# Later projections over whole weight rows with four result banks side by side

### What is the reference?

```python
def peer_ffn(h, w_q, sub_keys, u, v):            # blocks of 128 tokens
    def one_block(xb):
        q = (xb @ w_q).reshape(BLOCK, PEER_HEADS, 2, PEER_HALF)
        s = jnp.einsum('thcd,hcnd->thcn', q, sub_keys)
        top_s, top_i = lax.top_k(s, PEER_TOPK)
        cand_s = top_s[:, :, 0, :, None] + top_s[:, :, 1, None, :]
        cand_i = top_i[:, :, 0, :, None] * PEER_N_KEYS + top_i[:, :, 1, None, :]
        best_s, best_j = lax.top_k(cand_s.reshape(BLOCK, PEER_HEADS, -1), PEER_TOPK)
        eidx = jnp.take_along_axis(cand_i.reshape(BLOCK, PEER_HEADS, -1), best_j, axis=-1)
        g = jax.nn.softmax(best_s, axis=-1)
        ue, ve = u[eidx], v[eidx]                 # 8 x 16 rows of 2048 float32 each, per token
        act = jax.nn.gelu(jnp.einsum('thkd,td->thk', ue, xb), approximate=False)
        return jnp.einsum('thk,thkd->td', g * act, ve)

def odd_mixer(x, positions, norm_g, w_in, g_qa, w_uq, w_out):
    cq, k, v, ik, iw = jnp.split(rms_norm(x, norm_g) @ w_in, IN1_SPLITS, axis=-1)   # 848 columns
    uq = rms_norm(cq, g_qa) @ w_uq                # 512 -> 2048 + 1024 columns
    ...                                           # rotary, top-64 key selection, attention
    return x + o @ w_out                          # 2048 x 2048
# layer 0: x = x + even_mixer(x); x = x + peer_ffn(norm(x)); layer 1: the same with odd_mixer
```

### What does the change do?

From the second output projection of layer 0 on, a weight tile holds one whole row block: 128 partitions with one row of 8 KB each (2048 columns), in place of four row blocks of 512 columns. (`w_in1` comes as tiles of two rows of 848 columns, `w_uq1` as tiles of 2048 columns and then of two rows of 1024.) TensorE accumulates into four banks at once over the 16 tiles, and the result is complete only after the last tile. VectorE adds an output projection in one instruction of 2048 columns in place of four of 512. The queries are formed with tokens on the partitions (64 matmuls of 512 columns in place of 256 of 128), copied by ScalarE, and turned by 16 transposes. The first query projection of layer 0 stays as it was. VectorE's pieces are put at other, mostly earlier places, and TensorE shares the weighted sum in phases 3 and 5 from slot 40 on in place of slot 60.

```diff
-TRANSPOSES = [("h0", 0, 8), ("qk0", 0, 6), ("keys0", 0, 4), ("h1", 0, 4), ("h1", 1, 4)] + [
-    (name, b, n) for b in (0, 1) for name, n in (("h2", 4), ("cq", 1), ("qk1", 7), ("keys1", 4), ("h3", 4))]
-
-
-
-LARGE = [("in0_qkv", 0, 6, 3), ("in0_conv", 0, 12, 0), ("out0", 0, 8, 4)]
-SMALL = [("wq0", 0, 16, 4), ("out0", 1, 16, 4), ("wq0", 1, 16, 4)] + [
-    (name, b, tiles, chunks) for b in (0, 1)
-    for name, tiles, chunks in (("in1", 8, 2), ("uq", 6, 6), ("out1", 16, 4), ("wq1", 16, 4))]
+TRANSPOSES = [("h0", 0, 8), ("qk0", 0, 6), ("keys0", 0, 4), ("h1", 0, 4), ("h1", 1, 4), ("q0", 1, 4)] + [
+    (name, b, n) for b in (0, 1) for name, n in (("h2", 4), ("cq", 1), ("qk1", 7), ("keys1", 4), ("h3", 4), ("q1", 4))]
+
+
+
+
+LARGE = [("in0_qkv", 0, 6, 3, 3, 0), ("in0_conv", 0, 12, 0, 0, 0), ("out0", 0, 8, 4, 0, 4)]
+SMALL = [("wq0", 0, 16, 4, 4, 0), ("out0", 1, 16, 1, 0, 1), ("wq0", 1, 16, 1, 4, 0)] + [
+    (name, b, *row) for b in (0, 1)
+    for name, *row in (("in1", 8, 1, 2, 0), ("uq", 6, 2, 6, 0), ("out1", 16, 1, 0, 1), ("wq1", 16, 1, 4, 0))]
...
-SHARED = {1: 4, 3: 60, 5: 60}
+SHARED = {1: 4, 3: 40, 5: 40}
...
-            load_quarters("out0", 1, w_out0, tiles_l0)
-            load_quarters("wq0", 1, peer_wq0, tiles_l0)
+
+            def load_rows(name, b, w, rows):
+
+                w = w.rearrange("(k p) n -> k p n", p=P)
+                n0 = tiles_before(name, b)
+                for k in range(KT_):
+                    slot = (n0 + k) % WSLOTS
+                    sp.wait_ge(s_used, n0 + k + 1)
+                    sp.dma_start(rows[slot], w[k]).then_inc(s_loaded[slot], 16)
+
+            load_rows("out0", 1, w_out0, rows_l0)
+            load_rows("wq0", 1, peer_wq0, rows_l0)
...
-                w = w_in1.rearrange("(q k p) n -> q p k n", q=4, p=P)
-                for c, width in enumerate((CH, IN1_COLS - CH)):
-                    for q in range(4):
-                        sp.wait_ge(s_used, n + 1)
-                        sp.dma_start(tiles_l1[n % WSLOTS][:, :, 0:width], w[q][:, :, c * CH:c * CH + width]
-                                     ).then_inc(s_loaded[n % WSLOTS], 16)
-                        n += 1
+                w = w_in1.rearrange("(q k p) n -> q p k n", k=2, p=P)
+                for q in range(8):
+                    sp.wait_ge(s_used, n + 1)
+                    sp.dma_start(rows_l1[n % WSLOTS][:, 0:2 * IN1_COLS].rearrange("p (k n) -> p k n", k=2), w[q]
+                                 ).then_inc(s_loaded[n % WSLOTS], 16)
+                    n += 1
                 load_gain(4 + 2 * b)
...
-                w = w_uq1.rearrange("(k p) n -> p k n", p=P)
-                for c in range(6):
+                w = w_uq1.rearrange("(k p) n -> k p n", p=P)
+                for k in range(4):
                     sp.wait_ge(s_used, n + 1)
-                    sp.dma_start(tiles_l1[n % WSLOTS], w[:, :, c * CH:(c + 1) * CH]).then_inc(s_loaded[n % WSLOTS], 16)
+                    sp.dma_start(rows_l1[n % WSLOTS], w[k][:, 0:D]).then_inc(s_loaded[n % WSLOTS], 16)
                     n += 1
-                load_quarters("out1", b, w_out1, tiles_l1)
+                w = w_uq1.rearrange("(q k p) n -> q p k n", k=2, p=P)
+                for q in range(2):
+                    sp.wait_ge(s_used, n + 1)
+                    sp.dma_start(rows_l1[n % WSLOTS].rearrange("p (k n) -> p k n", k=2), w[q][:, :, D:D + 1024]
+                                 ).then_inc(s_loaded[n % WSLOTS], 16)
+                    n += 1
+                load_rows("out1", b, w_out1, rows_l1)
...
-                load_quarters("wq1", b, peer_wq1, tiles_l1)
+                load_rows("wq1", b, peer_wq1, rows_l1)
...
+            def copy_all_queries(layer, b):
+
+                act.wait_ge(chunk_done, chunk_before(f"wq{layer}", b) + 1)
+                for c in range(4):
+                    nc.scalar.copy(Q1[:, c * CH:(c + 1) * CH], bank(c)).then_inc(chunk_copied, 1)
+                copy_transposes(f"q{layer}", b)
...
-                copy_queries("wq1", b)
-                diagonals(3 + 2 * b, SHARED[3 + 2 * b], 112)
+                copy_all_queries(1, b)
+                diagonals(3 + 2 * b, SHARED[3 + 2 * b], 104)
                 gate_exp(1, b)
-                diagonals(3 + 2 * b, 112, SLOTS)
+                diagonals(3 + 2 * b, 104, SLOTS)
...
-            def small_loop(name, b, tiles, lhs, tokens, drained, d0):
-
-                n0, m0 = tiles_before(name, b), chunk_before(name, b)
-                with pe.Fori(0, 2) as i:
-                    for c in range(2):
-                        pe.wait_ge(drained, i * 2 + (d0 + c - 1))
-                        for t in range(4):
-                            n = n0 + 4 * c + t
-                            pe.wait_ge(s_loaded[n % WSLOTS], i * 32 + 16 * (n // WSLOTS + 1))
-                            chunk_tile(m0 + c, tiles[n % WSLOTS], lhs, 4 * t, KT_, tokens=tokens).then_inc(s_used, 1)
-                        chunk_ends(s_used, i * 8 + (WSLOTS + n0 + 4 * c + 4))
+            def whole_rows(name, b, rows, lhs, bank0=4):
+
+                n = tiles_before(name, b)
+                for k in range(KT_):
+                    pe.wait_ge(s_loaded[n % WSLOTS], 16 * (n // WSLOTS + 1))
+                    for c in range(4):
+                        last = nc.tensor.matmul(bank(bank0 + c), lhs[:, k, :], rows[n % WSLOTS][:, c * CH:(c + 1) * CH],
+                                                start=(k == 0), stop=(k == KT_ - 1))
+                    last.then_inc(s_used, 1)
+                    n += 1
+                chunk_ends(s_used, WSLOTS + n)
+
+            def all_queries(layer, b, rows):
+
+                whole_rows(f"wq{layer}", b, rows, HT1, 0)
+                n0, c0 = tr_before(f"q{layer}", b), copied_before(f"wq{layer}", b)
+                for n, (srcs, dst) in enumerate(transposes(f"q{layer}", b)):
+                    pe.wait_ge(chunk_copied, c0 + n + 1)
+                    for i, t in enumerate(srcs):
+                        last = nc.tensor.transpose(ps[:, n * 512 + i * P:n * 512 + (i + 1) * P], t, ident[:, :])
+                    last.then_inc(tr_done, 1)
+                pe.wait_ge(tr_copied, n0 + 4)
...
-            small_loop("out0", 1, tiles_l0, MTB[:, 1, :, :], None, chunk_added, added_before("out0", 1))
-            pe.wait_ge(chunk_added, added_before("out0", 1) + 4)
+            whole_rows("out0", 1, rows_l0, MTB[:, 1, :, :])
+            pe.wait_ge(chunk_added, added_after("out0", 1))
             pe.wait_ge(h_ready, norm_before(3))
+            pe.wait_ge(part_read, 4)
             transpose_stage("h1", 1)
-            small_loop("wq0", 1, tiles_l0, HT1, P, chunk_copied, copied_before("wq0", 1))
-            pe.wait_ge(chunk_copied, copied_before("wq0", 1) + 4)
+            all_queries(0, 1, rows_l0)
...
-                small_loop("out1", b, tiles_l1, MT1, None, chunk_added, added_before("out1", b))
+                whole_rows("out1", b, rows_l1, MT1)
...
             def out_pieces(layer, b):
 
-                m0 = chunk_before(f"out{layer}", b)
-                for c in range(4):
-                    dve.wait_ge(chunk_done, m0 + c + 1)
-                    cols = X[:, b, c * CH:(c + 1) * CH]
-                    V.tensor_tensor(cols, bank(4 * ((m0 + c) % 2)), cols, ALU.add).then_inc(chunk_added, 1)
-                    yield
-                dve.wait_ge(chunk_added, added_before(f"out{layer}", b) + 4)
+                dve.wait_ge(chunk_done, chunk_before(f"out{layer}", b) + 1)
+                V.tensor_tensor(X[:, b, :], bank(4, 4), X[:, b, :], ALU.add).then_inc(chunk_added, 1)
+                yield
+                dve.wait_ge(chunk_added, added_after(f"out{layer}", b))
                 norm(4 + 2 * b if layer else 2)
                 yield
                 yield from route(layer, b)
@@ -1286,15 +1339,15 @@
 
 
 
-            MIX_AT = (0, 6, 11, 12) + tuple(range(14, 26)) + (30,)
-            OUT_AT = (1, 3, 5, 6) + tuple(range(15, 21)) + (22, 23, 24, 25, 26, 28, 29)
+            MIX_AT = (0, 4, 7, 8) + tuple(range(10, 22)) + (30,)
+            OUT_AT = (0, 9, 10, 12, 13, 15, 16, 18, 19, 21, 22, 24, 25, 27)
             def first_pieces():
                 for c in range(1, 4):
                     yield from first_route(c)
                 yield from out_pieces(0, 1)
 
             pieces = first_pieces()
-            expert_dots(0, 0, 0, paced(pieces, tuple(range(9)) + (12, 14, 16, 18, 19), finish=False))
+            expert_dots(0, 0, 0, paced(pieces, tuple(range(9)) + (11, 12), finish=False))
             expert_sum(0, 1, paced(pieces, range(0, 26, 2)))
```

More of the change, by code:

```diff
@@ L91, in copied_before, with added_after @@
 def copied_before(name, b=0):
-    return sum(row[3] for row in ahead(LARGE + SMALL, name, b) if not row[0].startswith("out"))
+    return sum(row[4] for row in ahead(LARGE + SMALL, name, b))
 def added_before(name, b=0):
-    return 2 + sum(row[3] for row in ahead(LARGE + SMALL, name, b) if row[0].startswith("out"))
```

(92 more changed lines are left out.)

### What does the profiler show before the change?

How to read it: one execution, slowest core, us unless ns; L and a number is a source line. 1 busy time by engine, 2 the same in 40 slices (tenths; PEclk the granted TensorE clock), 3 DMA queues, 4 the chain that set the end, 5 groups by cost and what they waited for, 6 DMA issues and landing times.

```text
span 3457.2 us, 19454 instructions
## 1 busy us (share of the span) xinstructions
PE 1676.8 (49%) x5652; PEld 984.6 (28%) x5652; DVE 2482.5 (72%) x2786; ACT 275.0 (8%) x621; POOL 1652.7 (48%) x1042
## 2 busy tenths in 40 slices
PE   7999845454777543144558744145458730000000
PEld 3686642154322221121353221132155210000000
DVE  1021299675767487997647777998584889999998
ACT  1111100000111100000001100010001110000000
POOL 0011147467566463683525566578552543333332
PEclk9999977777999966567779966557778975555555
DMA  6344699999899999999998999899998999999997
GB/s 224 120 146 162 216 413 412 413 413 410 336 421 421 417 416 413 381 404 413 406 387 344 420 415 413 357 373 411 400 399 327 421 422 422 422 422 422 422 422 325
DMA packets 255062, 1288.24 MB, mean 373 GB/s; under 512 B 22784, under 2 KB 26880, under 8 KB 122496
## 3 DMA queue, kind: packets, MB, share of 16 engines
q0 software_dynamic: 147728, 1074.86, 75.5%
q1 hardware_dynamic: 107248, 212.37, 16.7%
HBM read 1285.05 MB, written 2.10 MB: 372 GB/s over the span
## 4 chain that ended last, share of the span: by engine, by line
DMA 39%; PE 21%; DVE 16%; issue 15%; POOL 6%; ACT 1%; DVEq 0%; POOLq 0%; SPq 0%; PEldq 0%; ACTq 0%
DVE ps L1100 9%; DMA ring<-in_peer_v,eidx 8%; PE ps L661 8%; DMA HT<-in_peer_wq 7%; POOL ring L452 6%; DMA HT<-in_w_out 5%; PE ps L677 4%; PE ps L657 4%; DMA MT<-in_w_out 4%; DMA PR<-in_w_out 4%; PE ps L778 3%; DMA PR<-in_w_uq 3%; DMA MT<-in_w_uq 3%; DMA PR<-in_peer_wq 2%; DMA MT<-in_peer_wq 2%
## 5 line engine op out<-in xcount | busy, mean ns | idle before, releaser
L452 POOL DMA_INDIRECT ring<-in_peer_u,eidx x512 | 877.7, 1714 | 707.2 <-DVE dots L1091 498.0
L452 POOL DMA_INDIRECT ring<-in_peer_v,eidx x512 | 743.2, 1452 | 775.3 <-DVE X L1100 280.5
L1091 DVE CUSTOM_DVE_ANT_0 kdup<-ring,H 128x2048 bf16<-128x2048 f32 x384 | 880.0, 2292 | 149.2 <-DMA ring<-in_peer_u,eidx 141.8
L1100 DVE SCALAR_TENSOR_TENSOR X<-ring,wgt,X 128x1024 f32<-128x1024 f32 (+1 forms) x384 | 625.5, 1629 | 230.0 <-DMA ring<-in_peer_v,eidx 223.9
L1100 DVE SCALAR_TENSOR_TENSOR ps<-ring,wgt,ps 128x2048 f32<-128x2048 f32 x128 | 301.5, 2355 | 20.3 <-DVE ps L1100 6.0
L1091 DVE CUSTOM_DVE_ANT_0 kdup<-ring,ps 128x2048 bf16<-128x2048 f32 x128 | 292.8, 2287 | 18.0 <-DMA ring<-in_peer_u,eidx 9.7
L778 PE MATMUL ps<-ring,KT 128*128 128x512 f32 x528 | 255.2, 610 | 74.7 <-ACT KT L537 33.4
L778 PE MATMUL ps<-ring,A 128*128 128x512 f32 x512 | 249.4, 613 | 69.5 <-ACT A L537 32.9
L661 PE MATMUL ps<-PR,MT 128*128 128x512 f32 x240 | 164.3, 850 | 171.9 <-DMA PR<-in_w_out 101.2
L657 PE MATMUL ps<-HT,PR 128*128 128x128 f32 x1024 | 157.6, 328 | 96.2 <-DMA PR<-in_peer_wq 93.2
L657 PEld LDWEIGHTS ps<-HT,PR 128*128 128x128 f32 x1024 | 153.5, 242 | 100.6 <-DMA PR<-in_peer_wq 91.6
(11 more groups left out here) (192 smaller groups left out, 1570.9 us busy)
## 6 DMA issues: line engine op xcount, KB each, us to landing
ring<-in_w_in SPq DMA_DIRECT2D x18, 2048.0 KB, 9.1
PR<-in_peer_wq SPq DMA_DIRECT2D x32, 1024.0 KB, 30.4
PR<-in_w_out SPq DMA_DIRECT2D x24, 1024.0 KB, 41.0
ring<-in_w_out SPq DMA_DIRECT2D x8, 2048.0 KB, 8.1
A<-in_peer_wq SPq DMA_DIRECT2D x16, 1024.0 KB, 35.1
A<-in_w_out SPq DMA_DIRECT2D x12, 1024.0 KB, 41.1
HT<-in_peer_wq SPq DMA_DIRECT2D x8, 1024.0 KB, 40.4
ring<-in_peer_u,eidx POOLq DMA_INDIRECT x512, 17.1
```

The lines of the kernel that those rows point to most:

```text
L452: pool.indirect_dma_start(ring[:, n % RING, :], None, table, bass.IndirectOffsetOnAxis(eidx[:, b, n:n + 1], 0)).then_inc(landed[n % RING], 16)
L1091: V.tensor_tensor_reduce(out=junk, in0=ring[:, s % RING, :], in1=last_h if phase == 6 else H[:, b, :], scale=1.0, scalar=0.0, op0=ALU.mult ...
L1100: V.scalar_tensor_tensor(out=acc, in0=ring[:, s % RING, 0:cols], scalar=weight, in1=acc, op0=ALU.mult, op1=ALU.add).then_inc(ring_free, 1)
```

### How long did it take before?

| what | value |
| --- | --- |
| time, median of 3 | 3463.57 us (3460.11 to 3464.02) |
| profiled execution: own time, span | 3459.03 us, 3457.2 us |
| VectorE busy | 2482.5 us (72%) |
| TensorE busy (matmul) | 1676.8 us (49%) |
| GpSimd busy | 1652.7 us (48%) |
| ScalarE busy | 275.0 us (8%) |
| moved by DMA | 1288.24 MB, mean 373 GB/s |
| GpSimd's queue (the gathers) | 147728 packets, 1074.86 MB |
| SyncE's queue (weights and the rest) | 107248 packets, 212.37 MB |

### Faster or slower?

Run time went down by 2.2%.

The changed kernel takes 3383.48 us (median of 4 runs, 3380.42 to 3385.05), against 3461.84 us for the kernel before beside it. The ratio is 0.9782 (95% interval 0.9769 to 0.9794), so the change saves 78 us.

A forecast was written before the change was run, and what follows sets the result against it. The prediction took the DMA engines to bound the kernel, except in some stretches. Its terms summed as 54 + 12 + 15 - 6 = 75 us saved, giving 3388 us, between 3350 and 3430 us.

The forecast's parts named there:

- The prediction's premise: Where the change acts, DMA engines bound the kernel except in some stretches; with the same bytes, only uncarried traffic can be won.
- roughly double the weights' share: Beside the gathers, 8 KB weight rows roughly double the weights' DMA share, so output and query projections end sooner.
- The prediction's 102 GB/s for before: Weight rate before the change, about 102 GB/s: a tile takes 41.0 us to land with four in flight.
- 54 us on three stretches: Waits at 840, 1800 and 2580 us, for the gelu and for ring buffers, go: 19, 22 and 13 us.
- 12 us for the stretches on both sides of the one at 2580 us: A guess of 12 us more won in the stretches on both sides of the one at 2580 us.
- 15 us on the higher mixed rate: 422 in place of 412 GB/s over perhaps half of the 1500 us in which weights run: some 15 us.
- 6 us for VectorE's limit in the mixer's stretches: Mixer pieces without weights: VectorE's limit stays or grows, as faster weights leave that stretch longer alone; 6 us taken off.
- TensorE's share from slot 40 on gives the routing its room: In the phases of the 1800 and 2580 us waits, sharing from slot 40 gives VectorE room for routing; within the 54 us.
- TensorE's cheaper query matmuls are hidden: In the query projections, TensorE's cheaper matmuls are hidden; no term in the sum.
- The way to a slower time: Weight bursts starve gathers, VectorE can't catch up; both blocks lose some 45 us more, the large addition waits: 3480 us.

### Why was the prediction right, and where it was off?

The main cause of the measured gain of 78 us is the size of the row pieces of the weights beside the 8 KB rows of the gathers. With the changed kernel's tiles brought in pieces of 2 KB the time was 3502.2 us, in pieces of 4 KB 3389.1 us, and in whole rows of 8 KB 3383.5 us. With all of VectorE's places and TensorE's share as before, 2 KB gave 3477.9 us and 8 KB 3382.6 us, which is 95 us for the piece size. (The smaller pieces come with a second DMA instruction for each tile; from 2 to 4 KB, at the same number of instructions, the time fell by 113 us.) The rest of the change without large pieces and new places, that is the tile order, the four banks, the single additions and the turned queries, costs some 20 us (3477.9 against 3457.3 us).

- The prediction's premise was that the DMA engines bound the kernel and that the bytes stay the same, so that only unused DMA time can be won. That held: both kernels move 1288.24 MB, and after the change the rate is 420 GB/s from 600 to 1300 us and 419 GB/s from 1420 to 2100 us. In stretches of 20 us, the time missing against 422 GB/s sums to 131 us before and 56 us after. The difference of 75 us has to be that of the profiled spans, the bytes being the same; the parts of it test the prediction's terms.
- It expected 8 KB rows to roughly double the weights' share. They did: a 1 MB tile came every 12.2 us with 2 KB pieces, every 7.5 us with 4 KB and every 4.97 us with 8 KB, or 86, 139 and 211 GB/s of 414, 417 and 422. That is 0.21, 0.33 and 0.50, as if weights and gathers took turns piece by piece (2/10, 4/12, 8/16). The prediction's 102 GB/s for before, taken from four tiles in flight over 41.0 us, was too high: a tile every 12.1 us is 87 GB/s, so the share rose by a factor of 2.4. The Trainium skill (DMA: Bandwidth & Descriptors, Queues, rings and completion order) has each DMA engine go round-robin between its queues, a packet of several descriptors at a time. The traces agree with such turns as far as the shares go, if both queues' packets hold about the same number of row pieces; no run here shows what a turn holds.
- It put 54 us on three stretches in which the gathers stood still: at 840 us for the gelu behind a late query projection, at 1800 and 2580 us for ring buffers that TensorE had yet to free. These are gone: 18.7, 21.6 and 12.8 us before (the last to 2640 us), none after, 53 us. GpSimd's longest wait for a buffer of TensorE fell from 48.5 to 5.2 us, and VectorE's 29.2 us for the gelu to at most 0.4 us. With 2 KB pieces and the old places the stalls are back, with 264, 235 and 274 GB/s in the 60 us from 840, 1800 and 2640 us on.
- It guessed 12 us for the stretches on both sides of the one at 2580 us. They were 6.4 us (2480 to 2520 us, where VectorE waited 27.5 us for an output projection, a cause the prediction did not name) and 6.6 us (2640 to 2660 us, the end of the stall), and both are gone. It put 15 us on the higher mixed rate, over "perhaps half" of the time with weights. The rate rose from 412 to 422 GB/s and was worth 19 us (26.3 to 7.5 us). That these two rough terms came so close is in part luck.
- It took off 6 us for VectorE's limit in the mixer's stretches. That grew by 9 us (35.3 to 44.4 us); in the worst stretch VectorE is busy 58.55 of 60 us at 300 GB/s.
- One step did not hold: that TensorE's share from slot 40 on gives the routing its room, as a part of the gain. With the places and the share both as before the time was 3382.6 us, the same as with both new (3383.5 us). At the new places the share from 40 on is worth some 6 us (3389.5 us with slot 60), which is small against the noise, and at the old places it costs 33 us (3416.0 us), since the gathers then wait for TensorE while it still forms the queries (223 and 96 GB/s in two stretches of 40 and 20 us). So the stalls went for the fast weights alone: the same places and share with whole rows had none of them, and with 2 KB pieces all three.
- The layout without large pieces was not priced at all. It is a loss of 20 us. A likely reason is that the result comes only after the last tile and is added at once: with 2 KB pieces at the old places VectorE waited 119 us for output projections, against 65 us in the kernel before, and 79 against 70 us for key scores. How the 20 us divide between the late result, the turned queries and the additions was not separated. That TensorE's cheaper query matmuls are hidden was not tested by itself.
- The way to a slower time that the prediction named was that gathers starved by weights in bursts could not be caught up with. With whole rows it did not come: the mixers' larger shortfall, 9 us, is all that was lost, and in phases 3 and 5 the rate from 1740 and 2520 us on is 421 and 422 GB/s.

### What carries over to other kernels?

Where a weight stream shares full DMA engines with gathers of 8 KB rows, its share of the rate grew with its contiguous pieces (only 2, 4 and 8 KB were tried, on this pair of queues). So weights that others wait for are worth bringing in long pieces; here 4 KB gave nearly all of it (3389 us) and 2 KB lost 119 us. Price such a change as unused DMA time stretch by stretch, since the bytes stay the same. And when work is handed from one engine to another from a certain slot on, move that slot together with the places of the work ahead of it: here the places alone gave 3389 us and the slot alone 3416 us, against 3383 us for both and for neither.

### What did the runs show of the hardware?

- Two queues shared the DMA engines nearly exactly by the size of their row pieces: 0.21, 0.33 and 0.50 of the rate for 2, 4 and 8 KB beside rows of 8 KB.
- The mixed rate depends little on it: about 414, 417 and 422 GB/s for the three, though SyncE's queue had 103792, 77168 and 62192 packets for the same 212 MB. The lower rate in all is 19 us of the gain over the kernel before; the rest of what small pieces cost comes from the time that a tile takes (12.2, 7.5 and 4.97 us from one to the next).
- TensorE's clock went with the pauses between tiles: from 620 to 690 us of the kernel before, with a tile every 12.1 us, the mean granted clock was 0.72 and a tile's eight matmuls took 5.2 to 6.7 us; from 515 to 580 us of after, with a tile every 4.97 us, it was 0.97 and they took 3.70 us.
